# Modulation tiles moved from the query stage to gates and values, and own keys of the second gate group ahead of its third logarithm

## The edit

Ten tiles leave the query stage and three the w2 stage. The gates of group 0 get six, the values 0 four more (20 to 24), the gates 1 four more (17 to 21), the values 1 one fewer (30 to 29). ADA_BEFORE, the number of tiles ahead of the query stage, goes from 83 to 96. In the second group's gates ScalarE runs own_keys(0) before the second logarithm and own_keys(1) before the third; the first group's order stays.

```diff
-ADA_GATES = ((0,) * KT, (3, 2, 2, 2, 2, 2, 2, 2))
-ADA_VALUES = ((4, 2, 2, 3, 3, 3, 2, 1), (4, 4, 4, 4, 4, 4, 3, 3))
-ADA_QUERIES, ADA_W2, ADA_Q1 = (2, 2, 1, 1, 1, 1, 1, 1), (3, 3, 3, 2, 2, 2, 2, 2), (0, 0)
+ADA_GATES = ((0, 0, 0, 0, 1, 1, 2, 2), (3, 2, 2, 3, 3, 3, 3, 2))
+ADA_VALUES = ((3, 3, 3, 3, 3, 3, 3, 3), (4, 4, 4, 4, 4, 4, 3, 2))
+ADA_QUERIES, ADA_W2, ADA_Q1 = (0,) * HEADS, (3, 3, 2, 2, 2, 2, 1, 1), (0, 0)
 ADA_BEFORE = ADA_TILES - sum(ADA_QUERIES) - sum(ADA_W2) - sum(ADA_Q1)
...
                 gate_log(0)
+                if g == 1:
+                    own_keys(0)
                 gate_log(1)
-                own_keys(0)
-                gate_log(2)
+                if g == 0:
+                    own_keys(0)
+                    gate_log(2)
                 own_keys(1)
+                if g == 1:
+                    gate_log(2)
                 gate_log(3)
                 decayed_keys(1)
                 gate_log(4)
```

## The computation

```python
c_act = jax.nn.silu(c)
...
    sh1, sc1, g1, sh2, sc2, g2 = jnp.split(c_act @ ada_w[l] + ada_b[l], 6, axis=-1)
    h = _modulate(_rmsnorm(x, norm_mix[l]), sh1, sc1)
...
    proj = h @ w_in
    zq, zf, zi, zg = jnp.split(proj, [HG_F_DIM, 2 * HG_F_DIM, 2 * HG_F_DIM + HG_V_DIM], axis=-1)
    log_f = jnp.logaddexp(jnp.log(lb), jnp.log1p(-lb) + jax.nn.log_sigmoid(zf))
    k = (1.0 - lb) * jax.nn.sigmoid(-zf)
    q = jax.nn.silu(zq.astype(jnp.float32))
...
    shift, scale = jnp.split(c_act @ kv_ada_w + kv_ada_b, 2, axis=-1)
```

## Where the time went without the edit

| | |
|---|---|
| time, median of 3 runs | 746.72 us (743.74 to 762.98) |
| the profiled execution: its own time | 746.29 us |
| its span on the slowest core (core 4) | 744.5 us (cores: 727.0 to 744.5) |
| TensorE (PE) busy | 661.2 us, 89% |
| VectorE (DVE) busy | 578.8 us, 78% |
| ScalarE (ACT) busy | 384.5 us, 52% |
| modulation tiles from the rings, DVE L915 | 66 + 33, 1220 and 1218 ns each |
| transfers | 166.44 MB, mean 224 GB/s |
| granted TensorE clock, mean of core 4 | 0.940 |

### Profiler output for the unedited kernel

How to read it: one execution, slowest core, us unless ns; L and a number is a source line. 1 busy time by engine, 2 the same in 40 slices (tenths; PEclk the granted TensorE clock), 3 DMA queues, 4 the chain that set the end, 5 groups by cost and what they waited for, 6 DMA issues and landing times.

```text
span 744.5 us, 9715 instructions; the slowest of 8 cores (727.0 to 744.5 us)
## 1 busy us (share of the span) xinstructions
PE 661.2 (89%) x3556; PEld 575.7 (77%) x3556; DVE 578.8 (78%) x932; ACT 384.5 (52%) x583; POOL 61.8 (8%) x114
## 2 busy tenths in 40 slices
PE   3699999989999859889689999999969789799995
PEld 3578778867788758878679999999957577588784
DVE  2599868876978669985597999878886835799895
ACT  5355851334511738322475666554456725688772
POOL 0001003211133012000000000011110000000000
PEclk9999999999999989989798999999979758799998
DMA  8997409974799899510172777899983964499820
GB/s 262 334 303 225 155 29 293 337 252 155 202 313 340 260 312 313 174 57 1 42 227 98 230 228 230 255 313 324 334 280 115 310 225 142 156 332 334 335 86 28
DMA packets 45631, 166.44 MB, mean 224 GB/s; under 512 B 4960, under 2 KB 5088, under 8 KB 45584
## 3 DMA queue, kind: packets, MB, share of 16 engines
q1 hardware_dynamic: 31424, 114.18, 47.2%
q0 software_dynamic: 14160, 51.65, 21.2%
HBM read 165.28 MB, written 0.52 MB: 223 GB/s over the span
## 4 chain that ended last, share of the span: by engine, by line
PE 38%; issue 29%; DVE 17%; DMA 11%; ACT 3%; POOL 1%; POOLq 0%; SPq 0%; DVEq 0%; ACTq 0%
PE bank L1370 38%; DMA ada_raw<-in_ada 5%; DVE w_lo L908 4%; DMA raw<-in_ada 3%; DVE ada_raw L915 2%; DMA raw<-in_weights 2%; DVE e_b L1057 1%; DVE h L442 1%; DVE x_all L970 1%; DVE raw L915 1%; DMA x_all<-in_xT 1%; DVE ada_h L915 1%; DVE a_own L1097 1%; ACT w_hi L556 0%; DVE ada_z L915 0%
## 5 line engine op out<-in xcount | busy, mean ns | idle before, releaser
L908 DVE TENSOR_TENSOR w_lo<-raw,w_hi 128x1024 fp32r<-128x1024 f32 x176 | 210.6, 1220 | 16.3 <-ACT w_hi L556 14.5
L1370 PE MATMUL bank<-w_hi,h 128*128 128x512 f32 x640 | 209.2, 410 | 5.2 <-ACT h L578 2.7
L556 ACT ACTIVATE w_hi<-raw 128x1024 fp32r<-128x1024 f32 x176 | 184.3, 1057 | 40.2 <-PE bank L1370 23.6
L1370 PEld LDWEIGHTS bank<-w_hi,h 128*128 128x128 f32 x640 | 120.7, 192 | 40.2 <-issue 13.4
L1370 PE MATMUL bank<-w_lo,h 128*128 128x512 f32 x320 | 125.9, 397 | 0.0
L915 DVE CUSTOM_DVE_ANT_0 ada_raw<-ada_raw,cact 128x1024 f32<-128x1024 f32 x66 | 79.5, 1220 | 24.2 <-DMA ada_raw<-in_ada 23.7
L1370 PE MATMUL bank<-hl,w_hi 128*128 128x384 f32 x288 | 88.5, 376 | 8.5 <-DVE hl L1177 8.5
L1370 PE MATMUL bank<-hid,w_hi 128*128 128x384 f32 x256 | 73.8, 362 | 1.4 <-DVE w_lo L908 1.4
L1370 PE MATMUL bank<-hl,w_lo 128*128 128x192 f32 x288 | 74.5, 259 | 0.0
L1370 PEld LDWEIGHTS bank<-w_lo,h 128*128 128x128 f32 x320 | 61.3, 192 | 13.8
L1370 PEld LDWEIGHTS bank<-hl,w_hi 128*128 128x128 f32 x288 | 56.3, 196 | 10.7 <-issue 9.2
(11 more groups left out here) (234 smaller groups left out, 1023.3 us busy)
## 6 DMA issues: line engine op xcount, KB each, us to landing
raw<-in_weights SPq DMA_DIRECT2D x176, 512.0 KB, 6.5
ada_raw<-in_ada POOLq DMA_DIRECT2D x63, 512.0 KB, 7.9
raw<-in_ada POOLq DMA_DIRECT2D x33, 512.0 KB, 7.7
x_all<-in_xT SPq DMA_DIRECT2D x8, 512.0 KB, 10.7
ada_h<-in_ada SPq DMA_DIRECT2D x8, 512.0 KB, 18.6
raw_h<-in_weights SPq DMA_DIRECT2D x1, 2560.0 KB, 14.9
ada_raw<-in_ada SPq DMA_DIRECT2D x3, 512.0 KB, 17.5
ada_raw<-in_weights SPq DMA_DIRECT2D x1, 1536.0 KB, 19.0
```

Source lines behind the costliest of these rows:

```text
L556: eng.activation(w_hi[:, v % SPLIT, :], raw_place(v), ACT.Copy).then_inc(hi_done, 1)
L908: eng.tensor_tensor(w_lo[:, v % SPLIT, :], raw_place(v), w_hi[:, v % SPLIT, :].bitcast(f32), ALU.subtract).then_inc(lo_done, 1)
L1370: return eng.matmul(o, a, b, start=start, stop=stop, skip_group_check=loose)
```

## Expected

TensorE was taken to bound the kernel around the change. From 746.7 us, minus 8.5 (lf_split wait), 2.5 (order) and 1 (w2 and clock), plus 2 (new waits), came about 736.5; predicted 737 us, range 730 to 745.

## Timing with the edit

The edit saved 1.6% of the run time.

The kernel takes 734.38 us after the change (median; 730.37 to 744.7) against 745.85 us before (743.74 to 762.98), a ratio of 0.984 with a 95% interval of 0.981 to 0.987: some 12 us less.

What follows compares the result with a forecast made beforehand.

Steps and rivals of the forecast that it cites:

- the main cause: Query stage: TensorE waits for lf_split on VectorE, held behind modulation tiles awaiting transfers; removing the tiles saves 8 to 9.7 us.
- about 1 us of clock: Query stage, 260 to 280 us: granted clock falls to 0.83; perhaps 1 us returns with no tile in the stage.
- The step that failed: First gates and values, second gates: transfer engines only 0.43 and 0.47 busy in two slices, so moved tiles should arrive in time.
- the gain of the new order: Second gates: own_keys(1) before the third logarithm removes about 2.5 us of TensorE's 2.7 us wait for k.
- new waits in the gates: Waits of lf and args behind four added tiles of second gates or six of first may take back 1 to 3 us.
- The w2 stage: Three modulation tiles leave the w2 stage, which gives 0 to 3 us.
- The strongest way to no gain: Second values run later than TensorE, VectorE reaches the first lf_split some 9 us late; stall only moved, about 746 us.

## Afterwards

### Why the prediction was right, and where it missed

The forecast was 737 us, some 10 us less than before, and the kernel takes 734.4 us. The direction and the main cause held; one of the terms had the wrong sign, and that the sum came out so near is in part luck.

**The main cause is the query stage, and it was read rightly.** The forecast said that TensorE stood there for VectorE's split of the log decays, which stood behind modulation tiles, which stood for their transfers, and that 8 to 9.7 us and about 1 us of clock would come back. The wait, 8.0 to 10.4 us on the cores of before, is 0.3 us on seven cores and 1.8 us on one, and the stage went from 45.4 to 34.0 us, 11.4 us less. Moving only these ten tiles out of it, while keeping one place of the second gates free of tiles, brought the kernel from 745.88 to 736.76 us (ratio 0.9856, interval 0.9787 to 0.9926) and the stage to 36.5 us; moving only the three w2 tiles left the stage at 45.9 us. The last 2.5 us of the stage came only with all the tables together, and no run says which tile gives them. The stage gave 2 us more than the wait, and the clock fits as the reason, though no run shows it by itself: before, the granted clock was 0.83 in the 20 us around the wait, a mean between TensorE's two levels of 1.2 and 2.4 GHz, and it is 1.00 there now. By the Trainium skill, "TensorE: Matmul & The Clock Gate", Part 1 (what's actually happening), the clock gate follows how busy the array has been; the trace agrees, with 11.62 us of matmuls in 20 at 0.83 before and 20.00 at 1.00 after on the same core.

**The step that failed is that the moved tiles would be there in time, and with it the gain of the new order.** The forecast took 2.5 us off for running the second own-key exponential ahead of the third logarithm, and put 1 to 3 us on for new waits in the gates. Alone, the order is worth it: with the old tables TensorE's wait for these keys went from 2.7 us to nothing and the second gates and values from 104.2 to 101.3 us. Under the new tables it is worth nothing that shows, because the keys wait for another engine. This is VectorE on core 3, at full clock, with the whole change, at the second tile of the second gates (start us, duration, operation, idle time before and what ended it):

```profile
154.20 0.69 DVE L1024 SCALAR_TENSOR_TENSOR lf<-bank,lf 128x512 f32<-128x512 f32 x1
154.92 0.70 DVE L1031 TENSOR_TENSOR bank<-bank,lf 128x512 f32<-128x512 f32 x1
158.48 1.23 DVE L920 CUSTOM_DVE_ANT_0 raw<-raw,cact 128x1024 f32<-128x1024 f32 x1 [2.85 <-DMA raw<-in_ada]
159.63 0.08 DVE L920 DVE_READ_ACCUMULATOR2_ANT ada_sum<- 128x1 f32 x1
160.37 1.23 DVE L920 CUSTOM_DVE_ANT_0 raw<-raw,cact 128x1024 f32<-128x1024 f32 x1 [0.66 <-DMA raw<-in_ada]
161.52 0.08 DVE L920 DVE_READ_ACCUMULATOR2_ANT ada_sum<- 128x1 f32 x1
161.52 0.68 DVE L1024 SCALAR_TENSOR_TENSOR lf<-bank,lf 128x512 f32<-128x512 f32 x1
162.12 0.67 DVE L1007 COPY z_row_ab<-bank 1x512 f32<-1x512 f32 x1
162.90 0.70 DVE L1031 TENSOR_TENSOR bank<-bank,lf 128x512 f32<-128x512 f32 x1
```

VectorE stands 2.85 and 0.66 us for two modulation tiles that haven't landed, and only then subtracts the logarithm (162.90) from which the key is made. Before the change the same subtraction, on the same core, began at 158.32 with no wait for the two tiles ahead of it. The chain that leads into TensorE's wait, on this core (start us, us, what), runs through two transfers:

```profile
133.34 8.07 DMA ada_raw<-in_ada
...
142.67 4.54 DVE w_lo L913 x4
...
149.80 10.55 DMA raw<-in_ada
...
160.37 1.23 DVE raw L920
...
162.90 0.71 DVE bank L1031
...
163.63 0.61 ACT k L609
...
164.37 5.79 PE bank L1375 x12
```

Two things make this transfer late. It is issued late: the ring has six slots, and a transfer is issued when the tile six places ahead of it has been used. These are the same issues and the same steps of VectorE on core 3 before the change:

```profile
137.65 0.53 POOL L526 DMA_DIRECT2D raw<-in_ada  x1 [0.74 <-DVE ada_sum L915]
138.90 0.53 POOL L526 DMA_DIRECT2D ada_raw<-in_ada  x1 [0.72 <-DVE ada_sum L915]
...
139.25 5.30 DVE L908 TENSOR_TENSOR w_lo<-raw,w_hi 128x1024 fp32r<-128x1024 f32 x4 [0.65 <-ACT w_hi L556]
...
152.83 1.21 DVE L915 CUSTOM_DVE_ANT_0 raw<-raw,cact 128x1024 f32<-128x1024 f32 x1
...
154.37 1.22 DVE L915 CUSTOM_DVE_ANT_0 ada_raw<-ada_raw,cact 128x1024 f32<-128x1024 f32 x1
...
158.32 0.70 DVE L1026 TENSOR_TENSOR bank<-bank,lf 128x512 f32<-128x512 f32 x1
```

and these the two issues after it:

```profile
148.65 0.53 POOL L526 DMA_DIRECT2D raw<-in_ada  x1 [5.16 <-DVE ada_sum L920]
149.80 0.53 POOL L526 DMA_DIRECT2D raw<-in_ada  x1 [0.62 <-DVE ada_sum L920]
```

Before, four tiles stood between VectorE's block of low parts (w_lo, four weight units at one go) and the second gates' first subtraction, one of the last step of the first values and three of the gates, so the transfers of the next two were issued ahead of the block. With three tiles in that last value step there are six, as many as the ring has slots, and the next two are issued only behind the block, 11 us later. Every trace shows this on its cores at full clock: four tiles where the first values are the old ones (before, and with only the w2 tiles moved), six where they are the new ones, and then, where two tiles stand at the gates' second step, a wait of 4.0 to 5.8 us for the keys. The transfer is also long, 10.55 us where the page's median is 7.4, and from 140 to 160 us the transfer engines are busy for 0.99 of the time at 337 GB/s; that the full engines make it long is likely and not shown by a run. The forecast had looked at 80 to 100 and 160 to 180 us, where they had room, and inferred that the tiles would be there in time; the stretch from 120 to 160, 0.92 to 1.01 busy already before, was not weighed, nor was the count of slots. VectorE also came to the second gates later: on another core (6) it was through with the block at 142.8 us before and at 145.5 us after. By the Trainium skill, "HBM Reference", Specifications (TRN2), a core whose neighbour streams too gets about 358 GB/s; the 337 GB/s at a share of 0.99 fit under that.

The price: TensorE's wait for the keys is 4.8 to 5.6 us on the four cores at full clock where it was 2.7, three of them show a granted clock of 0.94 over 140 to 200 us (0.97 to 1.00 on the cores of before), and the second gates and values take 110.1 us in place of 104.2. So where the forecast had -2.5 + 2, half a microsecond less, this stretch measured +5.9. Taking the modulation tiles away ahead of that one logarithm, with the total unchanged, brought it to 105.2 us. Moving the ten tiles alone already raised it to 108.6 (on the two cores at full clock), while adding four tiles to the second gates alone left the wait at 2.7 us: the debt comes from the tiles put into the first gates and values, not from those added to the second gates. The forecast had named the six of the first gates and the four of the second gates as possible, not the four of the first values. The count of slots points at the last step of the first values; how much is due to it and how much to the six tiles of the first gates, no run separates.

**The w2 stage was under-sized.** It was forecast to give 0 to 3 us, and the sum has 1 us for it and the clock of the query stage together; moving its three tiles alone made the kernel 3.4 us faster by the ratio (0.9955, interval 0.9921 to 0.999) and 1.8 by the medians. Of this, 1.5 us lie behind the stage: TensorE's wait for the normed activations fell from 5.5 to 4.0 us, since VectorE does one modulation tile fewer between the last w2 step and the norm. In the MLP itself 159.2 us became 156.0; its second half runs with the transfer engines full (0.96 to 1.02 from 480 to 540 us on two cores of before), so that every tile taken out is a transfer taken out. That this is why isn't shown by a run of its own.

**The strongest way to no gain did not come about where it was looked for.** It had the second values come late to the first lf_split. That wait is 0.3 us, and the stretch before it is longer by 5.9 us for a reason that lies some 90 us earlier.

The errors offset each other, and this is luck: the query stage gave 11.4 us and the MLP with the stretch behind it 3.7, 15.1 in all where 9.5 were counted (8.5 for the wait and 1 for the rest), and the second gates took 5.9 where 0.5 was to be gained. 2 to 3 us of the measured gain are not placed.

### What to carry to other kernels

When filler work with a prefetch ring is moved, look at the transfer engines over the whole path from its first slot to the last consumer, not only at the slices with room: what is put in early delays what comes through the next full stretch, and an in-order engine passes the lateness on. Count the tiles between a long block of other work and the next deadline: when they are as many as the ring has slots, the transfer for the deadline is issued only behind the block. Put no filler directly ahead of an operation whose result another engine is about to wait for, at the head of a stage above all; here two tiles taken from that place, one put a step later and one at the last step, gave 4.9 us of the stage back. Two edits that each gain alone need not add up: the order was worth 2.9 us by itself and nothing behind the late tiles.

### What the runs showed of the hardware that was not expected

In some executions part of the cores of a die ran at a granted clock of 0.81 for more than a hundred microseconds without any gap in their matmuls, while other cores of the same die were at 0.94 to 1.00. Windows of cores 0 and 3 (one die), the whole change, first core 0, then core 3:

```profile
80.00:140.00 60.00, 60.00 (x235) 47.17 (x235) 48.61 (x78) 24.33 (x40) 12.61 (x23) 0.81 0.69 214
140.00:200.00 60.00, 60.00 (x234) 48.80 (x233) 46.24 (x76) 20.85 (x31) 13.11 (x25) 0.81 0.83 270
```

```profile
80.00:140.00 60.00, 58.98 (x269) 46.13 (x268) 52.85 (x88) 27.14 (x43) 14.69 (x26) 1.00 0.78 238
140.00:200.00 60.00, 54.53 (x226) 42.08 (x225) 50.51 (x84) 23.63 (x36) 13.20 (x25) 0.94 0.85 275
```

Core 0 issues 235 matmuls in the first 60 us and core 3 269. By the Trainium skill, "TensorE: Matmul & The Clock Gate", Part 1 (seeing it yourself), a peak-current limit takes the whole die to 13/16 of the clock, which is 0.81; the number agrees, but what was measured here is not the whole die: cores 0 and 1 (and 4 and 5) were at 0.81 and cores 2 and 3 (and 6 and 7) were not. A core at 0.81 shows no wait for the keys at all, as TensorE, slower, comes there later than they do: it took 108.3 us for the second gates and values, of which it spent only the first 55 at 0.81, while the cores at full clock took 108.3 to 110.3. The lowered clock had cost it 11 to 13 us ahead of that stretch (it began at 154.5 to 155.4 us in place of 142.2 to 144.1). So a profile taken on such a core hides a wait that cores at full clock have.
